# Sums of squares of two norms: folded by VectorE and summed over partitions as two rounded parts, behind the first scaled slab

## The edit

At norms 2 and 3 VectorE adds the odd sum and the last square to the even sum. ScalarE rounds the folded sum to a high part in fp32r, and VectorE subtracts that to leave a low part. The product of ones takes those two parts, with a rounded copy of the ones, and stands behind slab 0, where it was behind feature tile 4 of that slab. The new tiles lie in memory that other tiles use at other times. Norm 4, at the end, keeps the float32 product of three tiles.

```diff
         x_norm = sb("x_norm", [P, KT, T], F32, scope)
+        stage = ExitStack()
+        ones_r = sb("ones_r", [P, P], F32R, stage)
+        stage.close()
         ada_end = sb("ada_end", [P, 6 * D_MODEL - KT * T], F32, scope)
+        stage = ExitStack()
+        sum_hi, sum_lo = sb("sum_hi", [P, T], F32R, stage), sb("sum_lo", [P, T], F32R, stage)
+        stage.close()
         square = sb("square", [P, 2, T], F32, scope)
...
                         last.then_inc(slab_done, 1)
                     elif p == Z_SLABS[n] - 1:
                         last.then_inc(z_used, 1)
-                    if p == 0 and k == 4:
-                        norm_pe(pe, n, None, use)
+                if p == 0:
+                    sums_pe(pe, n, use)
...
+        def sums_pe(pe, n, use):
+
+            mix_free(pe, 1, use)
+            pe.wait_ge(sum_lo_done, n)
+            for step, part in enumerate((sum_hi, sum_lo)):
+                for half in range(2):
+                    last = pe.matmul(mix[1][:, half, 0:HT], ones_r[:], part[:, half * HT:(half + 1) * HT],
+                                     start=(step == 0), stop=(step == 1))
+            last.then_inc(sq_summed, 1)
+
+        def fold_sums_dve(dve, n):
+
+            dve.wait_ge(sq_added, add_index(n, 6, None) + 1)
+            dve.tensor_tensor(sq_sum[:, 0, :], sq_sum[:, 0, :], sq_sum[:, 1, :], ALU.add).then_inc(sq_folded, 1)
+            dve.wait_ge(sq_folded, 2 * n - 1)
+            dve.wait_ge(sq_done, sq_index(n, KT - 1, None) + 1)
+            dve.tensor_tensor(sq_sum[:, 0, :], sq_sum[:, 0, :], square[:, 1, :], ALU.add).then_inc(sq_folded, 1)
+            dve.wait_ge(sq_folded, 2 * n)
+            dve.wait_ge(sum_hi_done, n)
+            dve.tensor_tensor(sum_lo[:], sq_sum[:, 0, :], sum_hi[:].bitcast(F32), ALU.subtract).then_inc(sum_lo_done, 1)
+
+        def sum_hi_act(act, n):
+
+            act.wait_ge(sq_folded, 2 * n)
+            act.activation(sum_hi[:], sq_sum[:, 0, :], ACT.Copy).then_inc(sum_hi_done, 1)
...
             scaled_lo_dve(dve, n, KT - 1)
+            fold_sums_dve(dve, n)
             dve.wait_ge(split_done, ST.index(Z_NEXT[n], 2, 0) + CREDIT)
             split_lo_dve(dve, Z_NEXT[n], 2, 0)
             norm_newton_dve(dve, n, None, use)
...
+            act.activation(ones_r[:], ones[:], ACT.Copy)
             act.preload_act_table_set("natural_log_exp_and_others")
             for k in range(KT):
                 scaled_hi_act(act, n, k)
                 square_act(act, n, k)
+            sum_hi_act(act, n)
             act.wait_ge(hi_done, ST.index(Z_NEXT[n], 2, 0))
             split_hi_act(act, Z_NEXT[n], 2, 0)
             norm_rstd_act(act, n)
```

More of the change, by code:

```diff
@@ L599, in build @@
         sq_added = sem("sq_added")
+        sq_folded, sum_hi_done, sum_lo_done = sem("sq_folded"), sem("sum_hi_done"), sem("sum_lo_done")
         LAST = {1: "down12", 2: "wo", 3: "down22"}
```

## What the kernel has to compute

```python
def rms_norm(x, w):
    xf = x.astype(jnp.float32)
    y = xf * lax.rsqrt(jnp.mean(xf * xf, axis=-1, keepdims=True) + EPS)
    return (y * w.astype(jnp.float32)).astype(x.dtype)
...
    x = x + 0.5 * g1 * swiglu(modulate(rms_norm(x, nw[0]), sh1, sc1), lp['ffn1_w13'], lp['ffn1_w2'])
    mix, s_ret, s_hg = mixer(modulate(rms_norm(x, nw[1]), sh2, sc2), s0_ret, s0_hg, use_rope, lp)
    x = x + g2 * mix
    x = x + 0.5 * g3 * swiglu(modulate(rms_norm(x, nw[2]), sh3, sc3), lp['ffn2_w13'], lp['ffn2_w2'])
```

## Where the time went without the edit

| | |
|---|---|
| time, median of 3 runs | 1875.17 us (1874.22 to 1877.31) |
| profiled execution | 1875.22 us, span 1873.4 us |
| TensorE matmul busy | 1838.6 us, 98% |
| TensorE weight load busy | 1804.7 us, 96% |
| VectorE busy | 1348.0 us, 72% |
| ScalarE busy | 716.7 us, 38% |
| GpSimd busy | 398.6 us, 21% |
| granted TensorE clock, mean | 0.996 |
| chain that ended last | TensorE 91%, VectorE 3%, ScalarE 3% |

### Its profile

How to read it: one execution, slowest core, us unless ns; L and a number is a source line. 1 busy time by engine, 2 the same in 40 slices (tenths; PEclk the granted TensorE clock), 3 DMA queues, 4 the chain that set the end, 5 groups by cost and what they waited for, 6 DMA issues and landing times.

```text
span 1873.4 us, 32184 instructions
## 1 busy us (share of the span) xinstructions
PE 1838.6 (98%) x12548; PEld 1804.7 (96%) x12548; DVE 1348.0 (72%) x2118; ACT 716.7 (38%) x1094; POOL 398.6 (21%) x210
## 2 busy tenths in 40 slices
PE   5999999999999999999999999999999999999997
PEld 1999999999999999999999999999999999999997
DVE  5778899885698888888855555654648778826855
ACT  3224432442276666666542224000124144403432
POOL 0450010005200000000044433555552600050010
PEclk9999999999999999999999999999999999999999
DMA  7333225121221111112152221333322422221312
GB/s 309 121 126 133 78 98 208 70 101 57 80 69 62 39 62 60 50 62 73 37 156 90 96 81 63 124 124 135 124 68 68 157 102 81 89 80 67 124 46 68
DMA packets 50455, 179.73 MB, mean 96 GB/s; under 512 B 6960, under 2 KB 11696, under 8 KB 45872
## 3 DMA queue, kind: packets, MB, share of 16 engines
q1 hardware_dynamic: 43776, 168.88, 25.7%
q10 hardware_dynamic: 6576, 9.43, 1.6%
HBM read 170.94 MB, written 4.72 MB: 94 GB/s over the span
## 4 chain that ended last, share of the span: by engine, by line
PE 91%; DVE 3%; ACT 3%; issue 1%; DMA 1%; ACTq 0%; SPq 0%; DVEq 0%
PE acc L410 56%; PE acc L1184 12%; PE mix L1184 9%; PE mix L1836 4%; PE acc L443 3%; PE mix L513 1%; ACT x_norm L1388 1%; PE mix L1868 1%; PE mix L2164 1%; PE mix L1855 1%; PE mix L2148 1%; DMA ada_head<-ada_scale_dram 1%; PE mix L1863 0%; PE mix L2159 0%; PE mix L660 0%
## 5 line engine op out<-in xcount | busy, mean ns | idle before, releaser
L384 POOL TENSOR_SCALAR w_hi<-raw 128x1024 fp32r<-128x1024 f32 x103 | 129.7, 1259 | 1397.2 <-PE acc L410 786.3
L410 PE MATMUL acc<-h_hi,w_hi 128*128 128x320 f32 x1664 | 393.4, 318 | 6.5 <-DVE h_lo L718 4.4
L410 PE MATMUL acc<-h_hi,w_lo 128*128 128x320 f32 x1664 | 381.9, 311 | 0.0
L410 PE MATMUL acc<-h_lo,w_hi 128*128 128x320 f32 x1664 | 381.6, 310 | 0.0
L410 PEld LDWEIGHTS acc<-h_hi,w_hi 128*128 128x128 f32 x1664 | 277.3, 190 | 10.0 <-issue 5.2
L410 PEld LDWEIGHTS acc<-h_hi,w_lo 128*128 128x128 f32 x1664 | 281.2, 189 | 0.0
L410 PEld LDWEIGHTS acc<-h_lo,w_hi 128*128 128x128 f32 x1664 | 281.1, 190 | 0.0
L386 POOL TENSOR_TENSOR w_lo<-raw,w_hi 128x1024 fp32r<-128x1024 f32 x103 | 270.0, 2622 | 8.6
L410 PE MATMUL acc<-u_hi,w_hi 128*128 128x320 f32 x704 | 163.8, 310 | 1.9 <-DVE w_lo L400 1.0
L410 PE MATMUL acc<-u_hi,w_lo 128*128 128x320 f32 x704 | 163.5, 310 | 0.0
L410 PE MATMUL acc<-u_lo,w_hi 128*128 128x320 f32 x704 | 163.5, 310 | 0.0
(11 more groups left out here) (320 smaller groups left out, 3618.0 us busy)
## 6 DMA issues: line engine op xcount, KB each, us to landing
raw<-w_dram SPq DMA_DIRECT2D x176, 512.0 KB, 3.8
pair_raw<-wp_dram SPq DMA_DIRECT2D x32, 1024.0 KB, 4.8
ada_raw<-ada_dram SPq DMA_DIRECT2D x56, 512.0 KB, 4.4
ada_head<-ada_scale_dram SPq DMA_DIRECT2D x8, 512.0 KB, 15.2
ada_head<-ada_shift_dram SPq DMA_DIRECT2D x8, 512.0 KB, 15.2
x<-x_dram SPq DMA_DIRECT2D x2, 1280.0 KB, 9.1
ret_swap<-pre ACTq DMA_DIRECT2D x32, 80.0 KB, 3.9
y_dram<-x SPq DMA_DIRECT2D x16, 160.0 KB, 1.9
```

Of the source, the lines that this page charges most:

```text
L384: pool.tensor_scalar(w_hi[:, slot, :], raw[:, slot, :], 1.0, 1.0, ALU.mult, ALU.mult).then_inc(hi_done, 1)
L410: last = pe.matmul(acc[g][:, b, 0:HT], w[:, s, k * P:(k + 1) * P], tile[:, b * HT:(b + 1) * HT], start=(k == 0 and n == 0), stop=(k == k_t ...
```

## Timing with the edit

New time over old: 1.0017, so close to no change.

The change takes 1878.14 us (median of 22 runs), the kernel before 1875.14 us in the same sessions: ratio 1.0017, 95% interval 1.0011 to 1.0023. It is 3.0 us slower, where 1873.1 us were forecast. The profiled execution took 1879.38 us, with a span of 1877.5 us, 4.1 us more than before.

A forecast was written before the change was run, and what follows sets the result against it. The prediction took TensorE as the limit where the change acts. Savings of 2.5 us at norms 2 and 3, less 0.4 given back by VectorE, about 2.1 us, bring 1875.2 to 1873.1 us, range 1870.8 to 1875.6.

The forecast's parts named there:

- Norm 2 would save 2.3 us: Norm 2, slab 0: parts ready at 496.1 us, slab ends at 495.8; TensorE waits 0.3 us and saves 2.3.
- At norm 3 TensorE would wait 2.4 us and still save 0.2: Norm 3, behind slab 0: slab ends at 1423.6 us, parts ready at 1426.0; TensorE waits 2.4 us and saves 0.2.
- The later factor would stay hidden: Behind slab 0: factor 0.3 us later in norm 2, 2.5 in norm 3, hidden because accumulators come free 7.1 us later.
- The strongest way to a slower kernel: Norms 2 and 3: VectorE's late parts and evacuations make TensorE stand 5 us at each, 1880 us; chance of slower 0.06.

## Afterwards

### Why the prediction was wrong

The prediction forecast 1873.1 us, 0.11% faster; the change takes 1878.14 us, 3.0 us slower than before. The main cause: at norm 3 the folded sum makes the norm's factor 2.2 us later (done at 1430.70 us for 1428.49 in the traces), VectorE's whole run of normed tiles slides by that much, and its last tiles fall into GpSimd's split of the next weights. Two instructions of VectorE that take 0.35 us when they run free (128 tokens each) then took 2.47 us each, and TensorE waited 2.5 us for the tiles. With nothing changed but GpSimd's split held back until the tiles are made, those tiles took 1.0 us each and the kernel 1874.71 us: 3.4 us less. That isn't all of norm 3's cost: with the change at norm 2 alone the kernel took 1872.61 us, 2.1 us less still. By the trace with the split held back, TensorE's stand for the low part and the lower clock behind it cost 1.3 us of that, and a wait of 0.8 us for the weights' low part most of the rest.

Point by point:

- **Norm 2 would save 2.3 us, because the cheaper product of ones stands behind slab 0 and its parts are ready 0.3 us after it.** Right. The product took 0.83 us (0.6 was forecast) for 3.23, the parts were ready at 495.65 us with slab 0 ending at 495.74, and the change at norm 2 alone made the kernel 2.7 us faster (1872.61 us).
- **At norm 3 TensorE would wait 2.4 us and still save 0.2.** The wait was right, 2.23 us. Missed was its price: behind it the granted clock fell to 1.2 GHz (0.60 on the mean of the next 3.5 us), and slabs 1 to 3 ended 1.4 us later instead of 0.2 earlier, of the 4.3 us that norm 3 loses up to the last tile in the trace. It is not the main cause: with the product of ones moved into slab 1 the stand was gone and the kernel took 1879.10 us, no less, because TensorE then waited 5.2 us for VectorE.
- **The later factor would stay hidden, since the accumulators of the scaled slabs come free a slab later.** This is the step that failed. The delay itself was forecast well (about 2.5 us; 2.6 by the traces, counted from the start of slab 0). The prediction followed the factor to the evacuations, and they indeed cost nothing in the change. It did not follow it to the normed tiles, which the first slab behind the scaled ones multiplies, and which VectorE makes between its other work. They had little to spare before: the last was done at 1453.3 us, and TensorE took it at 1454.42. VectorE's delay of 2.2 us grew to about 5 (the last tile done at 1458.3) through the collision.
- **The strongest way to a slower kernel was said to be late parts and late evacuations by VectorE, with TensorE standing 5 us at each norm and 1880 us.** The direction was real, and VectorE was the engine, but at norm 3 alone, and by the tiles and not by the evacuations.

The sizes agree by the medians: norm 2 alone -2.7 us, norm 3 alone +5.6 us, both +3.0. The traces give norm 3 4.4 us in the change and 6.1 us alone, so its cost isn't the same in both.

On the collision the Trainium skill, page "SBUF — State Buffer", section "Who interferes with whom", says that a VectorE instruction with two inputs in SBUF contends with a GpSimd instruction that reads SBUF, for ports that are locked exclusively. The trace agrees: the tile instructions read x_norm and h_hi, and two of them took 2.47 us, about one GpSimd subtraction of 2.68 to 2.71 us each. The same section says that a VectorE instruction with at most one SBUF input, outside the modes that use both pairs of ports, doesn't contend. The trace agrees in the one place looked at: in the kernel before, u_full<-acc,rstd, whose input acc lies in PSUM, took 0.81 us at 1453.29 us while GpSimd split the next weights (1452.72 to 1454.21).

What stays open: the profiled execution of the change also lost 2.2 us in retention, through a wait of 1.8 us and a fall of the clock behind it. With norm 2 changed alone the wait was 1.3 us, with the splits held back 1.0, with the product of ones in slab 1 0.8, with only norm 3 changed 1.7, and none of these traces showed a fall of the clock there, so the shift of norm 2 doesn't always bring it. How many executions have it was not traced; but 8 of the 22 executions of the change show a mean granted clock of 0.994, as the traced one does, and took 1879.2 to 1882.6 us, and the other 14, at 0.995 to 0.997, took 1876.4 to 1878.6 us. The median of those 14, 1877.7 us, is still 2.6 us above the kernel before, so the loss doesn't rest on one more fall of the clock. Holding the split back gives 2.1 us by the traces, from the first product of slab 0 at norm 3 to the end, and 3.4 us by the medians; the rest of 1.3 us may be such falls of the clock, and that was not shown. The split held back and the product of ones in slab 1 together were not tried.

### What to carry to other kernels

When a change delays a value, follow every reader of that value down to the engine that limits, and not only the nearest; the reader with the least slack can lie far on (here 28 us behind the factor). On an engine without gaps a delay doesn't shrink, and it can grow where its work slides into the time of an engine that it collides with, so look at what starts at fixed events of the limiting engine (here a split that starts when a slab has been read). An order in which the colliding engine waits for the short work can give more than the saving that was sought: here 3.4 us where 2.1 were forecast, though only against the changed kernel. The fastest kernel measured here has the change at norm 2 alone (1872.61 us), where the parts were ready when TensorE wanted them.

### What the runs showed of the hardware

A stand of TensorE of about 2 us was enough for the granted clock to fall, but not each time: behind a stand of 2.23 us it fell in the change and, at the same place, with the splits held back (0.50 from 1423.4 to 1425.7 us), but with norm 3 changed alone it did not fall behind a stand of 2.2 us, and fell behind the later one of 3.6. In retention it fell behind 1.8 us once and not behind 1.7. And a VectorE instruction on 128 tokens can cost as much as a GpSimd one on 1024 elements: 2.47 us for one of 0.35 beside GpSimd subtractions of 2.68 to 2.71 us.
